# Hybrid attention step: earlier arrivals at the rendezvous, the sample's steps moved, its values waited for apart, and its mix done over 512 value columns

**Trace summary.** How to read it: one execution, slowest core, us unless ns; L and a number is a source line. 1 busy time by engine, 2 the same in 40 slices (tenths; PEclk the granted TensorE clock), 3 DMA queues, 4 the chain that set the end, 5 groups by cost and what they waited for, 6 DMA issues and landing times.

```text
span 1311.2 us, 21705 instructions; the slowest of 8 cores (1301.9 to 1311.2 us)
## 1 busy us (share of the span) xinstructions
PE 1246.1 (95%) x8649; PEld 1187.0 (91%) x8649; DVE 571.7 (44%) x1396; ACT 429.5 (33%) x931; POOL 420.8 (32%) x515
## 2 busy tenths in 40 slices
PE   5999999899898999999999999999999989799999
PEld 3999999887788989999999999999889857699999
DVE  3555457554883541323123312232775645522222
ACT  5433234554674442222212221111543333410000
POOL 1322226754863673342224232420342133100000
PEclk8999999898999999999999999999999989899999
DMA  7122121611006436644555355210044260199920
GB/s 231 40 68 75 59 69 60 165 40 37 13 1 194 146 96 133 154 103 129 115 146 127 99 129 128 65 33 1 23 167 136 80 211 2 54 325 323 340 67 21
DMA packets 41940, 144.44 MB, mean 110 GB/s; under 512 B 4560, under 2 KB 12336, under 8 KB 40752
## 3 DMA queue, kind: packets, MB, share of 16 engines
q1 hardware_dynamic: 38512, 119.46, 29.3%
q10 hardware_dynamic: 3328, 23.59, 8.4%
HBM read 134.44 MB, written 25.35 MB: 122 GB/s over the span
## 4 chain that ended last, share of the span: by engine, by line
PE 80%; DVE 6%; ACT 4%; DMA 4%; POOL 3%; issue 2%; SPq 0%; POOLq 0%; DVEq 0%; ACTq 0%
PE ps L1778 52%; PE ps L1783 13%; PE ps L1960 3%; PE ps L2018 2%; PE ps L1859 2%; PE ps L1938 2%; DMA v_last_sb<-v_last 1%; POOL q_hi L978 1%; PE ps L1926 1%; DMA w_raw<-weights 1%; PE ps L1795 1%; PE ps L1927 1%; POOL q_lo L981 1%; PE ps L1989 1%; DMA x<-x 1%
## 5 line engine op out<-in xcount | busy, mean ns | idle before, releaser
L928 POOL TENSOR_TENSOR w_lo<-w_raw,w_hi 128x1024 fp32r<-128x1024 f32 x100 | 242.3, 2440 | 517.4 <-ACT w_hi L1070 517.3
L1778 PE MATMUL ps<-g_hi,w_hi 128*128 128x322 f32 x832 | 260.6, 313 | 2.6 <-DVE g_lo L1585 2.0
L1778 PE MATMUL ps<-g_lo,w_hi 128*128 128x322 f32 x832 | 259.3, 312 | 0.0
L1778 PE MATMUL ps<-g_hi,w_lo 128*128 128x322 f32 x832 | 259.2, 312 | 0.0
L1778 PE MATMUL ps<-h_hi,w_hi 128*128 128x322 f32 (+1 forms) x528 | 172.7, 327 | 0.0
L1070 ACT ACTIVATE w_hi<-w_raw 128x1024 fp32r<-128x1024 f32 x102 | 104.4, 1051 | 197.2 <-PE ps L1778 183.8
L1778 PE MATMUL ps<-h_lo,w_hi 128*128 128x322 f32 (+1 forms) x528 | 166.1, 315 | 0.0
L1778 PE MATMUL ps<-h_hi,w_lo 128*128 128x322 f32 (+1 forms) x528 | 165.9, 314 | 0.0
L1778 PEld LDWEIGHTS ps<-g_hi,w_hi 128*128 128x128 f32 x832 | 157.7, 190 | 3.4 <-issue 2.5
L1778 PEld LDWEIGHTS ps<-g_hi,w_lo 128*128 128x128 f32 x832 | 157.8, 190 | 0.3 <-issue 0.2
L1778 PEld LDWEIGHTS ps<-g_lo,w_hi 128*128 128x128 f32 x832 | 157.9, 190 | 0.0
(11 more groups left out here) (211 smaller groups left out, 2115.2 us busy)
## 6 DMA issues: line engine op xcount, KB each, us to landing
w_raw<-weights SPq DMA_DIRECT2D x120, 512.0 KB, 4.5
shifted_a<-cache_a ACTq DMA_DIRECT2D x8, 2044.0 KB, 15.5
w_whole_hi<-weights SPq DMA_DIRECT2D x28, 512.0 KB, 17.6
w_whole_lo<-weights SPq DMA_DIRECT2D x28, 512.0 KB, 18.2
x<-x SPq DMA_DIRECT2D x4, 1288.0 KB, 11.5
k_s_sb<-k_s SPq DMA_DIRECT2D x2, 1792.0 KB, 10.6
v_out<-stage ACTq DMA_DIRECT2D x10, 322.0 KB, 2.9
k_out<-k_stage ACTq DMA_DIRECT2D x10, 322.0 KB, 2.2
```

The lines of the kernel that those rows point to most:

```text
L928: nc.gpsimd.tensor_tensor(w_lo[slot][:], raws[raw_of(l, n)], w_hi[slot][:].bitcast(F32), ALU.subtract).then_inc(w_split[0], 1)
L1778: mm = pe.matmul(out, a[slot][:, at * P:(at + 1) * P], right[b], start=(first and i == 0), stop=(last and i == 2))
```

**Starting point.**

- median of 3 runs: 1315.47 us (1313.71 to 1316.34)
- the profiled execution: 1313.01 us, span of its slowest core 1311.2 us
- TensorE busy: 1246.1 us, 95% of the span
- VectorE / ScalarE / GpSimd busy: 571.7 / 429.5 / 420.8 us
- HBM traffic over the span: 122 GB/s
- granted clock, by core: 0.983 to 0.987
- attention of layer 0 / of layer 1: from about 228 us to 400 us / from about 1051 us to 1138 us

**Reference program.**

```python
def mix_inputs(...):            # h = rms_norm(x); q, k, v of both mixers from one projection; per-head norm, rope
...
def dilated_attention_sample(q, k_all, v_all):
    for w, d in DILATED_GROUPS:                      # ((128, 1), (512, 4), (2048, 16))
        idx = (l + jnp.arange(t))[:, None] - (jnp.arange(w // d + 1) * d)[None, :]
        kg, vg = jnp.take(k_all, idc, axis=1), jnp.take(v_all, idc, axis=1)
        s = jnp.einsum('nthd,ntjhd->nhtj', q, kg) * SCALE
        p, m, den = softmax_parts(s, None)
        outs.append(jnp.einsum('nhtj,ntjhd->nthd', p, vg) / den)
    return combine_dilations(outs, lses)
...
for layer in range(DEPTH):
    ...                                               # prompt: banded and dilated attention, then
    xp = mix_output_and_ffn(xp, oa, ob, *post)
    ...                                               # sample: the same weights, cached keys and values
    oa = dilated_attention_sample(qa, full_a[:, :, 0], full_a[:, :, 1])
    ob = window_attention_sample(qb, full_b[:, :, 0], full_b[:, :, 1], sink)
    xs = mix_output_and_ffn(xs, oa, ob, *post)
```

**Modification.**

- Arrivals: GpSimd arrives before it splits the first queries and rounds the weights; ScalarE arrives before it takes up the last projection unit, and waits where it did before.
- The sample's steps begin at loop turn 3 instead of 7 in layer 0, and at 2 instead of 0 in layer 1.
- The sample's loads keep their order, but the three of keys and mask and the three of values count on two semaphores. The scores wait for the first, `mix_a` for the second.
- The mixes: all 32 rows are multiplied by all 512 value columns (128 in the window part). VectorE keeps each row's own head by multiplying with a 0/1 table and writes the rest as zero, and two new steps, `pick_a` and `pick_b`, sum the rows of one token with a product of a 32x4 table.

```diff
-        self.sample_at = 7 if l == 0 else 0
-        turns = [(2, "near"), (3, "far"), (4, "window"), (7, "turn"), (8, "mix_a"), (9, "mix_b"), (14, "out")]
+        self.sample_at = 3 if l == 0 else 2
+        turns = [(2, "near"), (3, "far"), (4, "window"), (7, "turn"), (8, "mix_a"), (9, "mix_b"), (10, "pick_a"), (11, "pick_b"), (15, "out")]
...
-            at = max(self.ends[ti] + 4, self.sample_at + 10)
+            at = max(self.ends[ti] + 4, self.sample_at + 12)
...
-                for dst, src in ((k_s, io["k_s"][l]), (mask_s, io["c_mask_s"]), (k_last, io["k_last"][l]),
-                                 (v_near, io["v_near"][l]), (v_far, io["v_far"][l]), (v_last, io["v_last"][l])):
+                for dst, src in ((k_s, io["k_s"][l]), (mask_s, io["c_mask_s"]), (k_last, io["k_last"][l])):
                     sp.dma_start(dst[:], src).then_inc(sample_in.sem, 16)
+                for dst, src in ((v_near, io["v_near"][l]), (v_far, io["v_far"][l]), (v_last, io["v_last"][l])):
+                    sp.dma_start(dst[:], src).then_inc(sample_values_in.sem, 16)
...
+                arrive(pool)
                 for d in range(QS):
                     split_queries(d)
...
                     take_rest(base + NIN + 1)
-                arrive(pool)
...
                     n, w = windows_of(l, kind)
+                    if u == NIN - 1:
+                        arrive(act)
                     act.wait_ge(projected.sem, projected.at(l, u + 1))
...
-                meet(act, 3 * l + 1)
+                depart(act, 3 * l + 1)
...
-                    elif name in ("mix_a", "mix_b"):
-                        at = WA if name == "mix_b" else 0
+                    elif name == "mix_a":
+                        dve.wait_ge(beside.sem, beside.at(l, z.use[name] + 1))
+                        nc.vector.tensor_tensor(p_s[:, 0:WA].rearrange("q (h n) -> q h n", h=HA),
+                                                ps[0:NS, 7, 0:WA].rearrange("q (h n) -> q h n", h=HA),
+                                                own_head[:].unsqueeze(2).broadcast_to([NS, HA, HD]), ALU.mult).then_inc(beside_read.sem, 1)
+                    elif name == "mix_b":
...
+                    elif name in ("pick_a", "pick_b"):
+                        at = WA if name == "pick_b" else 0
...
-                    elif name in ("mix_a", "mix_b"):
-                        for h in range(HA):
-                            p, hh = divmod(h, 2)
-                            if name == "mix_a":
-                                part = slice(h * HD, (h + 1) * HD)
-                                parts = [(pt_s[:, c], v_near[:, c, part]) for c in range(4)] + \
-                                        [(pt_s[0:NFAR, 5 + r], v_far[:, r, part]) for r in range(TS)] + \
-                                        [(pt_s[0:TS, 9], v_rows[:, 1 + p, hh * HD:(hh + 1) * HD])]
...
-                            for c, (left, right) in enumerate(parts):
-                                mm = pe.matmul(ps[0:TS, 7, h * HD:(h + 1) * HD], left[:, h * TS:(h + 1) * TS], right,
-                                               start=(c == 0), stop=(c == len(parts) - 1))
+                    elif name == "mix_a":
+                        pe.wait_ge(sample_values_in.sem, sample_values_in.at(l, 48))
+                        parts = [(pt_s[:, c], v_near[:, c, :]) for c in range(4)] + \
+                                [(pt_s[0:NFAR, 5 + r], v_far[:, r, :]) for r in range(TS)] + \
+                                [(pt_s[0:TS, 9], v_rows[:, 1:NU, :].rearrange("t u n -> t (u n)"))]
+                        for c, (left, right) in enumerate(parts):
+                            mm = pe.matmul(ps[0:NS, 7, 0:WA], left, right, start=(c == 0), stop=(c == len(parts) - 1))
+                    elif name == "mix_b":
+                        pe.matmul(ps[0:NS, 7, 0:P], pt_s[:, 4], v_last[:], start=True, stop=False)
+                        mm = pe.matmul(ps[0:NS, 7, 0:P], pt_s[0:TS, 10], v_rows[:, 0, :], start=False, stop=True)
+                    elif name in ("pick_a", "pick_b"):
+                        at = 0 if name == "pick_a" else WA
+                        mm = pe.matmul(ps[0:TS, 7, 0:WA], step_rows[:], p_s[:, at:at + WA], start=True, stop=True)
```

More of the change, by code:

```diff
@@ L281, in constants @@
     c = {"c_ident": np.eye(P, dtype=np.float32), "c_ones": np.ones((P, P), np.float32),
-         "c_blocks": np.kron(np.eye(2), np.ones((HD, HD))).astype(np.float32)}
+         "c_own_head": np.kron(np.eye(HA), np.ones((TS, 1))).astype(np.float32),
+         "c_step_rows": np.kron(np.ones((HA, 1)), np.eye(TS)).astype(np.float32), "c_blocks": np.kron(np.eye(2), np.ones((HD, HD))).astype(np.float32)}
     t = tokens(core)
@@ L415, in trunk @@
         eps = tensor(ctx, "eps", [P, 1])
+        own_head = tensor(ctx, "own_head", [NS, HA])
+        step_rows = tensor(ctx, "step_rows", [NS, TS])
         lent = ExitStack()
@@ L659, in trunk @@
         beside_read = Signal("beside_read", *[len(z.use) for z in plan])
-        sample_in = Signal("sample_in", 16 * 6)
+        sample_in = Signal("sample_in", 16 * 3)
+        sample_values_in = Signal("sample_values_in", 16 * 3)
         s_exped = Signal("s_exped", 3)
@@ L829, in _ @@
             x_load(2)
-            for dst, name in ((ident, "c_ident"), (blocks, "c_blocks"), (sink_rows, "sink_rows")):
+            for dst, name in ((ident, "c_ident"), (blocks, "c_blocks"), (sink_rows, "sink_rows"), (own_head, "c_own_head"),
+                              (step_rows, "c_step_rows")):
                 sp.dma_start(dst[:], io[name]).then_inc(consts_in, 16)
@@ L1249, in _ @@
                                              ).then_inc(s_exped.sem, 1)
-                    if d == z.sample_at + 11:
-                        act.wait_ge(beside_read.sem, beside_read.at(l, z.use["mix_b"] + 1))
+                    if d == z.sample_at + 12:
+                        act.wait_ge(beside_read.sem, beside_read.at(l, z.use["pick_b"] + 1))
                         rms_rows(o_s, TS, ROW_NORMS[l].index("s"))
@@ L1391, in _ @@
                             take_rest(1)
-                    dve.wait_ge(consts_in, 16 * 3)
+                    dve.wait_ge(consts_in, 16 * 5)
                 else:
@@ L1592, in read_beside @@
                     if name == "near":
-                        dve.wait_ge(sample_in.sem, sample_in.at(l, 96))
+                        dve.wait_ge(sample_in.sem, sample_in.at(l, 48))
                         dve.wait_ge(beside.sem, beside.at(l, z.use[name] + 1))
@@ L1613, in read_beside @@
                         kept.then_inc(beside_read.sem, 1)
-                    elif name in ("mix_a", "mix_b"):
-                        at = WA if name == "mix_b" else 0
+                    elif name == "mix_a":
[4 more added lines that the diff above has]
+                    elif name == "mix_b":
+                        dve.wait_ge(beside.sem, beside.at(l, z.use[name] + 1))
+                        nc.vector.tensor_tensor(p_s[:, WA:2 * WA].rearrange("q (u h n) -> q u h n", u=NP, h=2),
+                                                ps[0:NS, 7, 0:P].rearrange("q (h n) -> q h n", h=2).unsqueeze(1).broadcast_to([NS, NP, 2, HD]),
+                                                own_head[:].rearrange("q (u h) -> q u h", h=2).unsqueeze(3).broadcast_to([NS, NP, 2, HD]),
+                                                ALU.mult).then_inc(beside_read.sem, 1)
+                    elif name in ("pick_a", "pick_b"):
+                        at = WA if name == "pick_b" else 0
                         if l == 0:
@@ L1687, in _ @@
                                 [R, HA, HD]), ALU.mult).then_inc(o_scaled.sem, 1)
-                    if d == z.sample_at + 12:
+                    if d == z.sample_at + 13:
                         scale_rows(o_s, TS, ROW_NORMS[l].index("s"))
@@ L1853, in sum_heads @@
                     if l == 0 and u == 0:
-                        pe.wait_ge(consts_in, 16 * 3)
+                        pe.wait_ge(consts_in, 16 * 5)
                     n, w = windows_of(l, kind)
@@ L1986, in beside_steps @@
                     if name == "near":
-                        pe.wait_ge(sample_in.sem, sample_in.at(l, 96))
+                        pe.wait_ge(sample_in.sem, sample_in.at(l, 48))
                         for p in range(NP):
@@ L2005, in beside_steps @@
                             mm = pe.transpose(ps[0:w, 7, c * NS:(c + 1) * NS], p_s[:, at:at + w], ident[0:NS, 0:NS])
-                    elif name in ("mix_a", "mix_b"):
-                        for h in range(HA):
-                            p, hh = divmod(h, 2)
-                            if name == "mix_a":
-                                part = slice(h * HD, (h + 1) * HD)
-                                parts = [(pt_s[:, c], v_near[:, c, part]) for c in range(4)] + \
-                                        [(pt_s[0:NFAR, 5 + r], v_far[:, r, part]) for r in range(TS)] + \
```

(9 more changed lines are left out.)

**Outcome.** New time over old: 0.9878, so faster.

The changed kernel took 1298.75 us (median of 4 runs, 1296.48 to 1301.9) against 1314.59 us beside it: ratio 0.9878, 95% interval 0.9862 to 0.9895, so 15.8 us or 1.2% faster. The profiled execution took 1296.48 us, span of its slowest core 1294.7 us. TensorE is busy 8.7 us less and the span is 16.5 us shorter.

What follows compares the result with a forecast made beforehand. TensorE, 95% busy, was taken to bound the kernel. Layer 0's rendezvous 5.5 us, layer 1's wait, clock and arrival 8.5 us and the mixes 6 us sum to 20 us, less 3 us: 1298 us, range 1291 to 1306.

Steps and rivals of the forecast that it cites:

- The rendezvous of layer 0: Layer 0 attention: earlier arrivals remove most of TensorE's 3.7 us wait for v, and 2 us return with the clock; together 5.5 us.
- The wait for the values in layer 1: Near scores of layer 1: the 4.6 us wait for the values' last transfer goes, and 3 us more return with the clock.
- ScalarE's earlier arrival in layer 1: Layer 1: ScalarE arriving earlier at the rendezvous should give about 1 us.
- The mixes: Both layers: the sample's mixes fall from 13.3 to 10.2 us, saving 3 us per layer, 6 us in all.
- The deduction of 3 us: Layer 0: moving the sample's steps takes filler from later tiles that wait; with what weight loads take back, 3 us deducted.

**Why the prediction came out, and which of its steps were wrong.**

The kernel became 15.8 us faster because TensorE, busy 95% of the time, got rid of three things in the two attention stages: a rendezvous that ended late in layer 0 (4.7 us came back when the early arrivals of GpSimd and ScalarE were both undone), part of the sample's mixing work in both layers (3.0 and 2.05 us came back when each head was again multiplied by its own 64 value columns), and a wait for cached values in layer 1 with the lower clock behind it (2.95 us in the median and 4.5 us in the mean of the cores came back when both things that remove it were undone together, 1.15 us of it by the steps' old turns alone). 1298 us was forecast and 1298.75 us measured. That the total came so close is partly luck. By its terms layer 0 should have gained 5.5 us (5.5 for the rendezvous, 3 for the mixes, less 3) and layer 1 11.5 us (8.5 and 3). They gained 8.85 and 8.3 us in the median of the cores, and the two misses cancelled.

**The rendezvous of layer 0, 5.5 us forecast: right in size, incomplete in cause.** The prediction named GpSimd as the last to arrive, behind a drain of 2.46 us, and TensorE's wait of 3.7 us for VectorE's copy of v. That wait fell to 0.3 us, the clock behind it rose from 0.50 to 1.00 on the slowest core, and the stage's beginning, from the end of the projections to the first far scores, fell from 9.24 to 4.88 us. With both early arrivals undone the stage took 4.7 us more. What the prediction didn't see is that GpSimd's earlier arrival alone hardly moves TensorE's start. With only ScalarE's arrival put back the far scores came 8.99 us behind the projection, nearly as late as with both back (9.23 us), and the stage took 3.4 us more than the changed kernel's. ScalarE then released VectorE 0.5 us after GpSimd had begun a 2.3 us tensor operation, and VectorE's first operation, 8 columns wide, was held for 1.82 us until that had ended. So GpSimd's early arrival needs ScalarE's beside it. The other half, ScalarE's early arrival without GpSimd's, was not run. The Trainium skill, "SBUF — State Buffer", section "SBUF: two separate sides", says that VectorE and GpSimd have one port pair in common, and that whichever starts first keeps it for the whole instruction while the other blocks; for VectorE it names operations in a two-port performance mode, and those with two SBUF inputs against a GpSimd operation that reads SBUF. The traces here agree as far as the blocking goes, with 1.82 us against 0.17 us for the same operation; whether this operation, which has one input, ran in such a mode is not shown.

**The wait for the values in layer 1, 4.6 us and 3 us of clock forecast: right mechanism, mis-sized.** The near scores of layer 1 stood behind the last load of values, and the wait went. But its 4.6 us and the 6.51 us of the near scores were read on the slowest core. Over the eight cores the wait was 2.64 us in the median (1.41 to 4.96) and the near scores took 5.32 us against 3.62 after, which makes 4.3 us and not 7.6. The prediction named both the wait for keys alone and the two turns of delay. The runs show that either suffices: with the delay kept, waiting for the values as well cost nothing (76.84 against 76.85 us), and with the old turns put back, waiting for keys alone met no wait either. With both undone a wait of 0.71 to 4.92 us was back on all eight cores. The delay brings another 1.15 us, which the prediction didn't have: with the old turns the attention of layer 1 took 77.99 us, and TensorE waited 1.0 us more in it in all, but not for a load.

**ScalarE's earlier arrival in layer 1, 1 us forecast: wrong.** With both arrivals put back the attention of layer 1 took 76.79 us against 76.85. VectorE had waited 3.4 us there for ScalarE. In the changed kernel it is released after 2.2 us, and then waits 1.0 us for TensorE's own first scores. VectorE's timeline, first before, then changed:

```profile
1052.16 0.17 DVE L1486 TENSOR_SCALAR neg_sinks<-params_sb 128x8 f32<-128x8 f32 x1 [3.43 <-ACTq L713]
```

```profile
1044.95 0.17 DVE L1494 TENSOR_SCALAR neg_sinks<-params_sb 128x8 f32<-128x8 f32 x1 [2.17 <-PEq L717]
...
1046.19 0.69 DVE L1544 CUSTOM_DVE_ANT_0 p_a<-ps,q 80x512 f32<-80x512 f32 x1 [1.03 <-PE ps L1946]
```

The wait of an engine that isn't the bottleneck was counted as if it were TensorE's.

**The mixes, 3 us per layer forecast: right in size in layer 0, about 1 us too large in layer 1.** By the prediction the mixing head by head took 13.3 us and the new form would take 10.2 us. Nine products of 512 columns took 7.96 and 8.03 us (8.0 forecast), each pick 1.0 us (0.9 forecast), and the two products of 128 columns together 0.7 us (0.45 forecast), so 10.8 us per layer. The added picks also wait for VectorE, 0.9 us in layer 0 and 0.6 us in layer 1, and these waits weren't in the sum. Instructions and waits together leave a gain of about 2 us per layer or less. With the mixing head by head put back layer 1 grew by 2.05 us in the median, as that gives, but layer 0 by 3.0 us, and what the rest of it is was not shown.

**The deduction of 3 us: wrong cause.** It was made for the sample's work leaving turns of layer 0 in which TensorE waits. With the old turns layer 0 took 163.13 us against 163.21: moving it cost nothing. The attentions gained 16.5 us in the mean, and 1.8 us of that were missing in the whole, where nothing was forecast. The projections of layer 0 began 1.3 us later, and those of layer 1 took 1.1 us longer, against 0.7 us gained in between. All six kernels with a part put back began late too (their projections of layer 0 ended at 227.2 to 228.0 us in the mean against 226.5 before). All of them load two more tables at the start, but that wasn't tested by itself. The 1.1 us are not clear of the scatter: among these six and the changed kernel, whose projections are the same, those of layer 1 took 108.1 to 109.5 us.

**What stays open.** In layer 0 the parts undone one by one add up to 7.6 us in the median (4.7 and 3.0, less 0.1) of 8.85 us, and to 8.1 of 7.7 us in the mean. In layer 1 they add up to 5.0 us in the median (2.05 and 2.95), and the stage had become 8.3 us shorter. In the mean they are 6.9 of 8.8 us. That difference lies at least in part in the clock: with the values' wait brought back, the near scores ran at the lower clock on three cores of eight, while before the change they did on all eight, behind waits that were in part shorter. Why was not settled.

**What to carry to other kernels.**

Let each engine arrive at a rendezvous as soon as it is done with the buffers that change hands, not when its own work is done, and do it for all late engines at once: the second latest, or an operation that holds up the engine released, takes the place of the one moved. A wait on a load can be removed by a later use or by a narrower semaphore; see whether one alone does it before both are credited. Read waits on all cores before they enter a sum, since the slowest core's wait here was 1.7 times the median.

**What the runs showed of the hardware.**

In these traces a VectorE operation stood still until a GpSimd operation had ended. One on 8 columns took 0.17 us by itself, 1.81 to 1.87 us behind a rounding of 128x1024 with two inputs, and 0.84 to 0.88 us behind a copy. In the kernel before, the q product of 128x644 took 0.83 us for one unit and 2.83 us for the last one, ending 0.7 us after GpSimd's 2.86 us rounding, as if it had begun only then. VectorE's and GpSimd's timelines:

```profile
222.26 2.83 DVE L1473 TENSOR_TENSOR q<-t_buf 128x644 f32<-128x644 f32 x1
```

```profile
221.54 2.86 POOL L928 TENSOR_TENSOR w_lo<-w_raw,w_hi 128x1024 fp32r<-128x1024 f32 x1
```

The granted clock did not follow the length of the last wait: behind 1.41 us of waiting it stood at 0.50 (1.2 GHz), behind 1.84 us in another kernel at 1.00 (2.4 GHz), with nearly the same work ahead of both (in the 16 us before, TensorE was busy 13.8 and 13.7 us). In the attention of layer 0 five cores of the kernel before took 3.2 us more than the other three (172.1 against 168.9 us) with the same wait for v (3.7 us on all eight): by the chain of waits the first far scores behind the rendezvous took 3.3 to 3.4 us on cores 0 and 5 and 1.95 us on core 3. After the change all eight lie within 0.7 us.
